# Moving the second tile's low part to GpSimd and splitting the count matmuls' signal in a hybrid decoder layer

## What was changed

GpSimd makes tile 1's low part in two passes (product, then difference), into the place where `xlo` of tile 1 is. VectorE's two pieces of it, 256 and 768 columns, are gone. The count matmuls signal after the three that the positions need; the totals and the transposed positions go to bank `U`, the matmul of the expert numbers to bank `T`. The router bias and the router weights share a semaphore. TensorE waits for the whole of tile 1's low part before the gather, where it waited for the first quarter.

```diff
+            pool.wait_ge(xn_dve, 8)
+            link(pool.tensor_scalar(normed1[:], x1[:, 1, :], stat[:, 3:4], None, ALU.mult))
+            pool.wait_ge(split_act, NT)
+            pool.tensor_tensor(xlo[:, 1].rearrange("p k q -> p (k q)"), normed1[:],
+                               xhi[:, 1].rearrange("p k q -> p (k q)").bitcast(F32), ALU.subtract).then_inc(split_pool, 1)
...
             route()
             dve.wait_ge(route_dve, 1)
             link(nc.vector.tensor_scalar(repl[:], repl[:], HUGE, None, ALU.is_equal))
-            low_part(1, slice(0, 2))
 
             dve.wait_ge(count_ps, 1)
...
             build_pick(0)
-            low_part(1, slice(2, KD))
-
+
+            dve.wait_ge(count_ps, 2)
             dve.wait_ge(order_pool, 1)
-            nc.vector.tensor_copy(cnt[:], ps[:, T, CNT:CNT + NE]).then_inc(cnt_dve, 1)
+            nc.vector.tensor_copy(cnt[:], ps[:, U, 0:NE]).then_inc(cnt_dve, 1)
...
             mm(pb[:, NE:2 * NE], upper[:], picked[:, 1, :], start=True, stop=False)
-            mm(pb[:, NE:2 * NE], ones_b[:], picked[:, 0, :], start=False, stop=True)
-            mm(pb[:, 2 * NE:3 * NE], ones_b[:], picked[:, 0, :], start=True, stop=False)
-            mm(pb[:, 2 * NE:3 * NE], ones_b[:], picked[:, 1, :], start=False, stop=True)
-            pt = ps[0:NE, T, 3 * NE:3 * NE + SEQ + 1]
+            mm(pb[:, NE:2 * NE], ones_b[:], picked[:, 0, :], start=False, stop=True).then_inc(count_ps, 1)
+            mm(ps[:, U, 0:NE], ones_b[:], picked[:, 0, :], start=True, stop=False)
+            mm(ps[:, U, 0:NE], ones_b[:], picked[:, 1, :], start=False, stop=True)
+            pt = ps[0:NE, U, NE:NE + SEQ + 1]
...
-            pe.wait_ge(split_dve, 2)
+            pe.wait_ge(split_dve, 1)
+            pe.wait_ge(split_pool, 1)
             pe.wait_ge(pick_dve, 1)
             for step in range(STEPS):
-                if step >= 1:
-                    pe.wait_ge(split_dve, 3)
```

More of the change, by code:

```diff
@@ L224, in hybrid_decoder_layer @@
     xlo = at("xlo", o_V + 8 * KB, [P, NT, KD, P], F32R)
+    normed1 = at("normed1", o_V + 12 * KB, [P, D])
     r = Space(o_O)
@@ L322, in hybrid_decoder_layer @@
             memT_loaded, x_loaded, mem_loaded, vec_loaded, wg_loaded, wV_loaded, kv_loaded, wo_loaded, x1_loaded,
-            rt_loaded, rb_loaded, consts, zeroed, ssq_act, std_act, xn_dve, diag_dve, row_ps, row_act,
+            rt_loaded, consts, zeroed, ssq_act, std_act, xn_dve, diag_dve, row_ps, row_act,
             xT_act, xT_dve, unit_ps, unit_act, unit_dve, conv_dve, z_ps,
@@ L327, in hybrid_decoder_layer @@
             x2T_dve, split_act, rt_ps, score_act, route_dve, count_ps, cnt_dve,
-            pick_dve, order_pool, perm_dve, perm_ps, ids_dve, gateT_ps, gateT_act, gatev_ps, split_dve, gather_ps, xg_act, xg_dve, gu_ps,
+            pick_dve, order_pool, perm_dve, perm_ps, ids_dve, gateT_ps, gateT_act, gatev_ps, split_dve, split_pool, gather_ps, xg_act, xg_dve, gu_ps,
             sg_act, h_dve, hT_ps, hTs_dve, pt_ps, S_act, gslot_dve, y_ps, yhi_act, ylo_dve,
@@ L334, in hybrid_decoder_layer @@
         ) = [ctx.enter_context(nc.semaphore(name)) for name in """
-            memT_loaded x_loaded mem_loaded vec_loaded wg_loaded wV_loaded kv_loaded wo_loaded x1_loaded             rt_loaded rb_loaded consts zeroed ssq_act std_act xn_dve diag_dve row_ps row_act xT_act xT_dve
+            memT_loaded x_loaded mem_loaded vec_loaded wg_loaded wV_loaded kv_loaded wo_loaded x1_loaded             rt_loaded consts zeroed ssq_act std_act xn_dve diag_dve row_ps row_act xT_act xT_dve
             unit_ps unit_act unit_dve conv_dve z_ps bc_act mask_pool w_dve
@@ L339, in hybrid_decoder_layer @@
             score_act route_dve count_ps cnt_dve
-            pick_dve order_pool perm_dve perm_ps ids_dve gateT_ps gateT_act gatev_ps split_dve gather_ps xg_act xg_dve gu_ps sg_act h_dve hT_ps hTs_dve pt_ps S_act gslot_dve y_ps             yhi_act ylo_dve ov_pick_dve ov_gather_ps ov_xg_act ov_xg_dve ov_pt_ps ov_S_act
+            pick_dve order_pool perm_dve perm_ps ids_dve gateT_ps gateT_act gatev_ps split_dve split_pool gather_ps xg_act xg_dve gu_ps sg_act h_dve hT_ps hTs_dve pt_ps S_act gslot_dve y_ps             yhi_act ylo_dve ov_pick_dve ov_gather_ps ov_xg_act ov_xg_dve ov_pt_ps ov_S_act
             ov_gslot_dve ov_gu_ps ov_sg_act ov_h_dve ov_hT_ps ov_hTs_dve ov_y_ps ov_yhi_act ov_ylo_dve
@@ L525, in _ @@
             sp.dma_start(w_rt[:], w_router[0].rearrange("(p k) e -> p k e", k=KD)).then_inc(rt_loaded, 16)
-            sp.dma_start(rbias[:], router_bias[0].partition_broadcast(P)).then_inc(rb_loaded, 16)
+            sp.dma_start(rbias[:], router_bias[0].partition_broadcast(P)).then_inc(rt_loaded, 16)
             load_shared("high")
@@ L559, in _ @@
                 else:
-                    sp.wait_ge(split_dve, NT + 1)
+                    sp.wait_ge(split_dve, 1)
+                    sp.wait_ge(split_pool, 1)
                     sp.wait_ge(residual_ps, 1)
@@ L1223, in evac_x2T, with low_part @@
                                         vec[:, c:c + 4].unsqueeze(2).to_broadcast([P, 4, P]), ALU.mult).then_inc(x2T_dve, 1)
-            def low_part(t, ks=slice(0, KD)):
+            def low_part(t):
                 dve.wait_ge(split_act, t + 1)
-                nc.vector.scalar_tensor_tensor(xlo[:, t, ks].rearrange("p k q -> p (k q)"), x1[:, t, ks.start * P:ks.stop * P],
-                                               stat[:, 2 + t:3 + t],
-                                               xhi[:, t, ks].rearrange("p k q -> p (k q)").bitcast(F32), ALU.mult,
+                nc.vector.scalar_tensor_tensor(xlo[:, t].rearrange("p k q -> p (k q)"), x1[:, t, :], stat[:, 2 + t:3 + t],
+                                               xhi[:, t].rearrange("p k q -> p (k q)").bitcast(F32), ALU.mult,
                                                ALU.subtract).then_inc(split_dve, 1)
@@ L1270, in _ @@
             evac_x2T(1, 0)
-            dve.wait_ge(rb_loaded, 16)
+            dve.wait_ge(rt_loaded, 32)
             dve.wait_ge(consts, 3)
@@ L1303, in _ @@
             build_pick(0)
-            low_part(1, slice(2, KD))
+            dve.wait_ge(count_ps, 2)
             dve.wait_ge(order_pool, 1)
-            CNT, CNT_COL = NT * NE, 3 * NE + SEQ
-            nc.vector.tensor_copy(cnt[:], ps[:, T, CNT:CNT + NE]).then_inc(cnt_dve, 1)
-            link(nc.vector.scalar_tensor_tensor(key_col[:], ps[0:NE, T, CNT_COL:CNT_COL + 1], 64.0, bcol[:], ALU.mult, ALU.add))
+            CNT_COL = NE + SEQ
+            nc.vector.tensor_copy(cnt[:], ps[:, U, 0:NE]).then_inc(cnt_dve, 1)
+            link(nc.vector.scalar_tensor_tensor(key_col[:], ps[0:NE, U, CNT_COL:CNT_COL + 1], 64.0, bcol[:], ALU.mult, ALU.add))
             dve.wait_ge(cnt_dve, 1)
@@ L1314, in _ @@
             nc.vector.tensor_scalar(perm[:], rank_row[:], rank[:], None, ALU.is_equal).then_inc(perm_dve, 1)
-            nc.vector.tensor_scalar(pos_T[:], ps[0:NE, T, 3 * NE:3 * NE + SEQ], 513.0, None, ALU.add).then_inc(perm_dve, 1)
+            nc.vector.tensor_scalar(pos_T[:], ps[0:NE, U, NE:NE + SEQ], 513.0, None, ALU.add).then_inc(perm_dve, 1)
             link(nc.vector.tensor_tensor(gatew[:], repl[:], score[:], ALU.mult))
@@ L1319, in _ @@
             dve.wait_ge(perm_ps, 1)
-            nc.vector.tensor_copy(ids[:], ps[0:1, U, 0:NV]).then_inc(ids_dve, 1)
+            nc.vector.tensor_copy(ids[:], ps[0:1, T, 0:NV]).then_inc(ids_dve, 1)
             link(nc.vector.tensor_scalar(stat[:, 4:6], stat[:, 4:6], 1e-20, None, ALU.add))
@@ L1677, in _ @@
             project(10)
-            pe.wait_ge(rt_loaded, 16)
+            pe.wait_ge(rt_loaded, 32)
             router(0, 0)
@@ L1727, in order_ids @@
                 pe.wait_ge(cnt_dve, 1)
-                mm(ps[0:1, U, 0:NV], row[0:NE, :], perm[:], start=True, stop=True).then_inc(perm_ps, 1)
+                mm(ps[0:1, T, 0:NV], row[0:NE, :], perm[:], start=True, stop=True).then_inc(perm_ps, 1)
             def order_slots():
```

## The program it belongs to

```python
h = rms_norm(x, g)                          # 256 x 1024, two tiles of 128 tokens
scores = sigmoid(h @ w_router)              # 64 experts
choice = scores + router_bias
# of 8 groups the 4 with the largest sum of their two best; then the 8 best experts in them
_, eidx = top_k(where(emask, choice, -inf), 8)
w = take_along_axis(scores, eidx); w = w / (w.sum() + 1e-20) * 2.5
for e in experts:                           # 64 routed, one shared
    acc += gate[:, e] * ((silu(h @ wg[e]) * (h @ wu[e])) @ wd[e])
out = x + acc
```

## Where the time went without the edit

| what | before |
|---|---|
| time, median of three runs (lowest to highest) | 591.81 us (591.77 to 592.23) |
| span of the profiled execution | 590.2 us |
| busy: TensorE, VectorE, ScalarE, GpSimd | 94%, 35%, 27%, 4% of the span |
| HBM read | 225.90 MB, 385 GB/s over the span |
| DMA share, 134 to 138 us, 140 to 141 us, 150 to 450 us | 1.00, 0.14, 1.01 |
| TensorE's wait for `cell_three` weights (line L1762), one wait | 13.0 us |
| clock-keeping matmuls behind the counts (L1692) | 134.81 to 135.51 us |
| matmul of the expert numbers (L1728), their copy (L1320) | from 138.71, from 139.08 us |
| first load of a chosen expert issued | 140.34 us |

### One profiled run, no edit

One profiled execution on the slowest core, in us unless ns is written; L12 is line 12 of the kernel. 1 busy time (PEld: TensorE's weight loads), 2 busy tenths in 40 slices (PEclk: granted clock), 3 DMA queues, 4 the chain that ended last, 5 costly groups with the idle time before them and its releaser, 6 DMA issues.

```text
span 590.2 us, 8293 instructions
## 1 busy us (share of the span) xinstructions
PE 554.5 (94%) x3148; PEld 305.1 (52%) x3149; DVE 209.2 (35%) x532; ACT 159.5 (27%) x307; POOL 24.3 (4%) x78
## 2 busy tenths in 40 slices
PE   8999998999999999999999999999979999379994
PEld 6978874465454444455445454555444444134441
DVE  2879787665234322220122222222220222102212
ACT  5786375252222222220022222222220222101112
POOL 1015240000000000000000000000000000000000
PEclk9999999999999999999999999999997999879999
DMA  8996559639999999999999999999999999999993
GB/s 319 419 420 279 224 204 426 234 148 361 410 415 405 423 420 420 426 430 420 428 424 425 424 421 426 425 427 426 424 427 427 428 423 437 426 418 406 417 408 146
DMA packets 26776, 227.50 MB, mean 385 GB/s; under 512 B 3184, under 2 KB 3312, under 8 KB 7664
## 3 DMA queue, kind: packets, MB, share of 16 engines
q1 hardware_dynamic: 26592, 226.93, 92.7%
q10 hardware_dynamic: 144, 0.03, 0.0%
HBM read 225.90 MB, written 1.05 MB: 385 GB/s over the span
## 4 chain that ended last, share of the span: by engine, by line
PE 81%; DMA 10%; DVE 4%; ACT 3%; issue 1%; SPq 0%; DVEq 0%; ACTq 0%
PE ps L1762 32%; PE ps L1791 14%; PE ps L1721 9%; PE ps L1801 7%; DMA cell_two<-in_w_e 5%; DMA cell_three<-in_w_e 4%; PE ps L1626 4%; PE ps L1522 4%; PE ps L1489 3%; PE ps L1503 2%; PE ps L1782 1%; PE ps L1511 1%; PE ps L1768 1%; DMA wA<-in_w_qk 1%; PE ps L1774 1%
## 5 line engine op out<-in xcount | busy, mean ns | idle before, releaser
L1762 PE MATMUL ps<-cell_two,xg 128*64 128x512 f32 (+2 forms) x496 | 111.1, 623 | 17.5 <-DMA cell_three<-in_w_e 13.0
L1791 PE MATMUL ps<-cell_d,e_hT 128*64 128x512 f32 (+2 forms) x440 | 87.8, 597 | 2.4 <-DVE e_hT L1385 1.5
L1762 PE MATMUL ps<-cell_gu,xg 128*64 128x512 f32 (+2 forms) x416 | 78.3, 595 | 0.0
L1382 DVE TENSOR_TENSOR e_h<-e_sg,ps 128x256 f32<-128x256 f32 x28 | 11.8, 422 | 185.6 <-ACT e_sg L897 185.6
L1762 PEld LDWEIGHTS ps<-cell_two,xg 128*64 128x64 f32 (+2 forms) x496 | 34.7, 133 | 82.3 <-issue 82.3
L897 ACT ACTIVATE e_sg<-ps 128x256 f32<-128x256 f32 x28 | 10.8, 385 | 207.9 <-PE ps L1762 207.9
L1440 DVE SCALAR_TENSOR_TENSOR ylo<-ps,gslot,yhi 128x512 fp32r<-128x512 f32 x52 | 39.0, 751 | 72.4 <-ACT yhi L908 72.4
L1721 PE MATMUL ps<-pick,xhi 128*128 128x256 f32 x224 | 58.5, 300 | 0.3 <-DVE pick L1298 0.3
L908 ACT ACTIVATE yhi<-ps,gslot 128x512 fp32r<-128x512 f32 x52 | 35.8, 688 | 69.8 <-PE ps L1791 69.8
L1721 PE MATMUL ps<-pick,xlo 128*128 128x256 f32 x224 | 54.3, 281 | 0.0
L1721 PEld LDWEIGHTS ps<-pick,xhi 128*128 128x128 f32 x224 | 42.2, 189 | 19.1 <-issue 18.8
(11 more groups left out here) (336 smaller groups left out, 674.4 us busy)
## 6 DMA issues: line engine op xcount, KB each, us to landing
cell_two<-in_w_e SPq DMA_DIRECT2D x31, 2048.0 KB, 25.3
cell_d<-in_w_e SPq DMA_DIRECT2D x51, 1024.0 KB, 20.8
cell_gu<-in_w_e SPq DMA_DIRECT2D x48, 1024.0 KB, 15.1
cell_three<-in_w_e SPq DMA_DIRECT2D x9, 3072.0 KB, 22.8
wo<-in_w_out SPq DMA_DIRECT2D x1, 4096.0 KB, 12.5
wA<-in_w_qk SPq DMA_DIRECT2D x7, 512.0 KB, 10.8
wR<-in_w_rest SPq DMA_DIRECT2D x3, 1024.0 KB, 28.6
wV<-in_w_v SPq DMA_DIRECT2D x1, 2048.0 KB, 18.9
```

Of the source, the lines that this page charges most:

```text
L1762: last = mm(ps[side * w:(side + 1) * w, U, :], rows(k, slice(side * w, (side + 1) * w)), weight[:, k - k0, :], start=k == 0, stop=k == KD - 1)
L1791: last = mm(ps[side * w:(side + 1) * w, Y[half], :], e_hT[:, kk, side * w:(side + 1) * w], n[:, kk, half * 512:(half + 1) * 512], start=kk ...
```

## A guess before measuring

The prediction took the kernel behind the routing as bound by the stream of weights. It summed +1.9 us for VectorE's wait and -0.3 us gained to +1.6, less swallowed waits +1.5: 593.3 us, range 591.4 to 594.5.

## Measured

Change in run time: +0.3%.

| | before | after |
|---|---|---|
| median of 15 runs each (lowest to highest) | 591.81 us (590.93 to 593.63) | 594.43 us (592.75 to 596.4) |
| ratio | 1 | 1.003, 95% interval 1.0018 to 1.0042 |
| profiled execution: its own time, span | span 590.2 us | 593.05 us, span 591.2 us |
| mask of picked experts starts | 133.96 us | 136.12 us |
| gather starts | 135.82 us | 137.67 us |

The change costs time. The ratio times 591.81 us is 1.8 us (1.1 to 2.5); the two medians lie 2.6 us apart, and the two profiled spans 1.0 us. Executions of one and the same kernel differ by about 2 us (most times of the kernel before lie near 591.8 or near 593.7 us), so a median depends on how many of each kind it holds, and the text goes by the ratio.

The account below looks back on a forecast made before the run.

Parts of the forecast that it names:

- that wait: Routing chain: VectorE's two-input addition at 131.53 us would wait for GpSimd's second pass until about 133.4, costing 1.9 us.
- waits that the later start swallows: Behind the routing: a small deduction for the later start, taking the sum from +1.6 to +1.5 us.
- The step behind it: GpSimd's second pass starts when the high part ends at 130.99 us and runs to about 133.4, 2.5 us as upper bound.
- That the two engines exclude each other: GpSimd's selects took 2.58 us beside a two-input VectorE pass of 2.38 us, so such passes cannot overlap.
- the dearer case: GpSimd's first pass also holds back the addition at 129.79 us, the second addition falls behind too; total near +2.7 us.
- The gain of about 0.3 us: Between routing mask and gather: without the low part's 0.48 us quarter, positions start earlier, limited by TensorE's clock-keeping matmuls until 135.51.
- The second, 1.01 us piece: The later low part leaves VectorE too, but expert numbers wait for TensorE's place in the gather, not for it.
- That a delay of the expert numbers reaches the end nearly whole: Behind the routing: chosen experts' loads start only once expert numbers are known, so a shift of that chain reaches the end.
- The way to the other side: VectorE is not held back by a GpSimd that started first; only the 0.3 us gain is left, 591.5 us.

Follow-up runs that it names:

- second pair of traces: The changed kernel repeated unaltered (594.79 us, ratio 1.0034), its trace set beside the changed kernel with tile 1's low part given back to VectorE (592.15 us).

## Looking back

### Why the prediction was right

Main cause: the changed kernel is slower because GpSimd's new pass with two inputs (131.48 to 133.83 us) holds VectorE's addition with two SBUF inputs, which is on the chain from routing to expert numbers. The addition took 2.36 instead of 0.19 us. With GpSimd's passes left out it took 0.19 us again and the kernel 591.94 us, ratio 1.0 to the kernel before (0.9983 to 1.0017); with them the ratio was 1.003 (1.0018 to 1.0042), and 1.0034 in a repeat.

Point by point:

- The sum was +1.9 us for that wait, -0.3 us for work taken off VectorE and -0.1 us for waits that the later start swallows: +1.5 us, 593.3 us in all. Measured: a median of 594.43 us, just inside the range that ended at 594.5, or by the ratio +1.8 us (1.1 to 2.5), 593.6 us. The gather started 2.17 - 0.32 = 1.85 us later, and the first chosen load 1.78 us later. That the sum came so near is in part luck: the wait was 0.27 us longer than forecast, and in the traces 0.5 us was made up on the way to the last group where 0.1 was forecast.
- The size of the wait was put at 1.9 us and was 2.17. The step behind it missed: GpSimd's second pass was said to start when ScalarE's high part ended, at 130.99 us, because the first pass was taken to be at most 2.5 us long (twice the 1.27 us of a two-input pass of 512 columns). A one-input pass of 1024 columns took 2.85 us, longer than the two-input pass of 2.35 us, so the second began at 131.48 and the wait ended at 133.87 instead of 133.4. It began only 0.03 us ahead of the addition, where the forecast had 0.54 us. What the addition would have cost had it come first wasn't tried at this place; with the addition replaced by a reduction, which isn't held, the next two-input instruction behind it took 1.43 us instead of 0.17.
- That the two engines exclude each other was read from the trace before, where GpSimd's selects had been stretched to 2.58 us under a two-input VectorE pass. No row showed VectorE as the one that waits, and the prediction said so; now one does. The Trainium skill, "SBUF — State Buffer", section "Who interferes with whom", says that "a DVE instruction with two SBUF inputs contends with a GpSimd instruction that reads SBUF". The trace agrees for GpSimd's pass with two inputs. It was not so for the pass with one: two VectorE additions with two SBUF inputs at 129.77 and 130.59 us took 0.23 and 0.20 us inside it, and with the second pass made one-input the group addition took 0.20 us. Why GpSimd's selects, which have one input too, waited under VectorE's pass (2.58 us for two that take 0.54 elsewhere in that trace) is open.
- Hence the dearer case, in which the first pass holds the addition at 129.79 us as well (+2.7 us), didn't come about.
- The gain of about 0.3 us was right: 0.32 us at the gather. Splitting the count signal alone, with the low part on VectorE, gave 0.05 us; taking the low part off VectorE gave the rest, up to where TensorE's clock-keeping matmuls end. The second, 1.01 us piece was put at nothing for the expert numbers, but in the trace before TensorE stood 0.15 us for it inside the gather (at 136.99 us). Without it the gain grew to 0.39 us at the first chosen load.
- That a delay of the expert numbers reaches the end nearly whole was right in kind, and too high in size. In the profiled runs 1.71 of 1.78 us were left at 431 us, 1.97 us where the wait for the last `cell_three` weights ended, and 1.25 us in the last group; in a second pair of traces 2.12 us at that wait and 1.23 us in the last group. The forecast let waits swallow 0.1 us. What took 0.7 us was TensorE's clock behind the wait: it became full at about 524.3 us before and 524.8 us after although the second kernel's matmuls started 1.97 us later, so fewer of them ran at the lower level, and the stretch took 8.74 instead of 9.48 us.
- The way to the other side was a VectorE that isn't held, 591.5 us. With GpSimd's passes left out it wasn't held, and the kernel took 591.94 us beside 592.23 of the kernel before. With GpSimd's second pass made one-input the addition wasn't held either and one run took 591.36 us, but the gather started as before (135.81 us), because the mask instruction took 0.45 instead of 0.23 us; so this run is no sign of the gain of 0.3 us.

Not settled: with the passes left out the first load came 0.39 us earlier and TensorE was still 0.40 us ahead at 431 us, but the weights for which it waits at 443 us released it only 0.11 us earlier, and the last group came 0.03 us earlier. So the gain was lost in the stream of weights; why those weights didn't land earlier was not tried.

### What to carry to other kernels



### What the runs showed of the hardware

- GpSimd's product of one tensor with a scalar per row, 128x1024 float32, took 2.85 us; the difference of two tensors of the same size took 2.35 us. Eight differences of 128 columns took 3.34 us together, 1.0 us more, with VectorE's two-input instructions between them.
- GpSimd's product of a tensor with a scalar left two-input VectorE instructions alone (0.20 us), while a one-input `tensor_scalar` of VectorE from and to SBUF took 0.45 instead of 0.23 us and ended 0.08 us after GpSimd. The Trainium skill, "SBUF — State Buffer", section "Who interferes with whom", names `tensor_scalar` among the instructions that can take the shared ports; the one row that this case has fits it.
- A two-input pass of GpSimd left VectorE's reduction (0.19 us) and maxima (0.25 us for two) alone.
- A later arrival of weights was partly paid back by the clock, and not in proportion. After waits of 4.46 and 4.24 us TensorE was granted the low clock until about 449 us before and just short of 450 us after, and the kernel released 1.48 us later ran its 64 matmuls 1.0 us faster (8.77 against 9.77 us). After waits of 13.03 and 13.93 us the kernel released 1.97 us later took 8.74 instead of 9.48 us to the next result. In the changed kernel with the group sum made by a reduction, TensorE was released 1.10 us late at both waits and got back under 0.1 us at each (9.70 and 9.40 us).
